# Key projection fed row block by row block, and x and its token rows sent from GpSimd's queue

**Profile.** The page is one execution under the profiler, slowest core; times in us unless marked ns, Lnnn a source line. Parts: engine busy times, 40 slices in busy tenths (PEclk is TensorE's granted clock), DMA queues, the critical chain, the costliest instruction groups (busy, mean ns, idle before and its releaser), DMA issues.

```text
span 1325.9 us, 27603 instructions
## 1 busy us (share of the span) xinstructions
PE 1319.6 (100%) x10156; PEld 1294.4 (98%) x10156; DVE 854.1 (64%) x1313; ACT 632.8 (48%) x921; POOL 113.7 (9%) x163
## 2 busy tenths in 40 slices
PE   9999999999999999999999999999999999999999
PEld 8999999989999999999999999999999999999999
DVE  7768888775666578656554666564656655556664
ACT  7765666688444466434332443333434333344332
POOL 0021001210523112000001000001000001000000
PEclk9999999999999999999999999999999999999999
DMA  9985445755847855765548645447654546754554
GB/s 382 327 249 183 149 146 184 218 168 191 317 156 209 298 179 191 285 206 165 168 161 316 205 157 175 161 165 281 234 173 157 174 159 249 274 160 156 175 166 159
DMA packets 77693, 272.74 MB, mean 206 GB/s; under 512 B 8604, under 2 KB 17644, under 8 KB 75952
## 3 DMA queue, kind: packets, MB, share of 16 engines
q1 hardware_dynamic: 59184, 215.51, 48.0%
q0 software_dynamic: 18304, 56.31, 12.9%
q10 hardware_dynamic: 144, 0.09, 0.0%
HBM read 259.12 MB, written 13.77 MB: 206 GB/s over the span
## 4 chain that ended last, share of the span: by engine, by line
PE 92%; DVE 3%; DMA 2%; ACT 2%; issue 1%; SPq 0%; DVEq 0%; ACTq 0%
PE g L552 87%; PE m L552 4%; DMA raw<-in_stream 2%; DVE wlo L1551 1%; ACT arena L1056 1%; DVE b_lo L1537 0%; ACT whi L1074 0%; DVE arena L1534 0%; DMA arena<-in_memT 0%; DVE arena L1537 0%; PE m L757 0%; PE m L812 0%; PE m L786 0%; DVE a_lo L1537 0%; ACT b_hi L1056 0%
## 5 line engine op out<-in xcount | busy, mean ns | idle before, releaser
L1551 DVE TENSOR_TENSOR wlo<-raw,whi 128x1024 fp32r<-128x1024 f32 x388 | 475.2, 1235 | 304.9 <-ACT whi L1074 288.3
L1074 ACT ACTIVATE whi<-raw 128x1024 fp32r<-128x1024 f32 x388 | 408.7, 1060 | 458.4 <-PE g L552 403.3
L552 PE MATMUL g<-a_hi,whi 128*128 128x288 f32 x1632 | 350.6, 297 | 0.0
L552 PE MATMUL g<-a_lo,whi 128*128 128x288 f32 x1632 | 347.2, 295 | 0.0
L552 PE MATMUL g<-a_hi,wlo 128*128 128x288 f32 x1632 | 346.3, 295 | 0.0
L552 PE MATMUL g<-b_lo,whi 128*128 128x288 f32 x1344 | 288.3, 295 | 0.0
L552 PE MATMUL g<-b_hi,whi 128*128 128x288 f32 x1344 | 288.2, 295 | 0.0
L552 PE MATMUL g<-b_hi,wlo 128*128 128x288 f32 x1344 | 287.0, 295 | 0.0
L552 PEld LDWEIGHTS g<-a_hi,whi 128*128 128x128 f32 x1632 | 260.4, 188 | 4.3 <-issue 3.4
L552 PEld LDWEIGHTS g<-a_lo,whi 128*128 128x128 f32 x1632 | 262.3, 188 | 0.0
L552 PEld LDWEIGHTS g<-a_hi,wlo 128*128 128x128 f32 x1632 | 260.6, 188 | 0.0
(11 more groups left out here) (193 smaller groups left out, 747.3 us busy)
## 6 DMA issues: line engine op xcount, KB each, us to landing
raw<-in_stream SPq DMA_DIRECT2D x388, 512.0 KB, 3.6
arena<-v_scratch POOLq DMA_DIRECT2D x8, 2048.0 KB, 12.5
arena<-in_state_C POOLq DMA_DIRECT2D x16, 512.0 KB, 8.9
arena<-in_kdT POOLq DMA_DIRECT2D x8, 512.0 KB, 9.8
arena<-in_cache_mem_v POOLq DMA_DIRECT2D x8, 512.0 KB, 9.4
out_s_C<-arena POOLq DMA_DIRECT2D x8, 512.0 KB, 4.1
arena<-in_xT SPq DMA_DIRECT2D x4, 576.0 KB, 8.8
arena<-in_memT SPq DMA_DIRECT2D x4, 512.0 KB, 7.1
```

What stands on the lines that cost most here:

```text
L552: return pe.matmul(out, lhsT, rhs, start=start, stop=stop, skip_group_check=True)
L1074: act.activation(whi[:, s], raw[:, s], ACT.Copy).then_inc(sem["hi_done"], 1)
L1551: dve.tensor_tensor(wlo[:, s], raw[:, s], f32(whi[:, s]), SUB).then_inc(sem["chunk_split"], 1)
```

**Timings so far.**

| | before |
|---|---|
| median of 3 runs | 1327.25 us (1326.89 to 1327.65) |
| the profiled execution | 1327.67 us, span 1325.9 us |
| TensorE busy | 1319.6 us, 100% of the span |
| VectorE, ScalarE, GpSimd busy | 854.1, 632.8, 113.7 us |
| share of TensorE in the chain that ended last | 92% |
| DMA moved, first slices of 33 us | 382, 327, 249, 183 GB/s (mean of the span 206) |
| low half of a chunk on VectorE (L1551) | 1235 ns each |
| high half of a chunk on ScalarE (L1074) | 1060 ns each |

**Task.**

```python
def memory_kv(mem, norm_mem, wk, wv, k_norm):
    mn = rms_norm(mem, norm_mem)                                          # 256 memory tokens
    k = rms_norm((mn @ wk).reshape(B, N_MEM, X_HEADS, X_HD), k_norm)      # 2048 -> 512
    v = (mn @ wv).reshape(B, N_MEM, X_HEADS, X_HD)                        # 2048 -> 512
    return k, v

def trunk_layer(x, ...):
    h = rms_norm(x, p['norm_mix'])
    proj = h @ p['w_in']            # qk_m | v_m | o_m | gates | q_a | k_a | v_a
    ...                             # mLSTM and sliding-window heads, w_out
    x = x + cross_attend(rms_norm(x, p['norm_x']), mem_k, mem_v, ...)
    u = rms_norm(x, p['norm_ffn']) @ p['w_up']
    x = x + jnp.square(jax.nn.relu(u)) @ p['w_down']
```

**Patch.** The stream's first eight chunks go by row block: both column halves of 512 rows, then the next rows. The two halves are summed in M[2:4] and G[2:4] side by side and copied out after chunk 7. So two memory tiles are prepared for each chunk, where it was four for each of the first four. x is sent from GpSimd's queue once chunk 0 is used, and x's token rows behind it, once the memory is split. `x_prep` moves to chunks 4 to 9, and all three `x_squares` stand beside chunk 9, ahead of the split of chunk 12. The window's values and two bias tiles are loaded later. The memory's value projection (`mv`) takes the loop order of `first_chunk`.

```diff
-    out = tiles(w["wk_x"][0], every, range(0, XW, CW))
+    out = []
+    for r in every:
+        out += tiles(w["wk_x"][0], (r,), range(0, XW, CW))
...
                 chunk(b, ins["stream"][RING + b], b + 1)
-                load(xT[:, CK * b:CK * b + CK, :], ins["xT"][:, CK * b:CK * b + CK, :], sem["x_in"][b])
...
-                if j == 0:
-                    sp.wait_ge(sem["mem_hi"], 16)
-                    sp.wait_ge(sem["mem_lo"], 16)
-                if 2 <= j < 4:
-                    load(xtok[:, j - 2, :], ins["x_prompt"][0, (j - 2) * P:(j - 1) * P, :], sem["xtok_in"][j - 2])
-                if j == 3:
-                    load(xdec, ins["x_quarters"], sem["xtok_in"][2])
...
-        for kt in range(12, KT):
-            beside[0].append(("mem_prep", kt))
+        for kt in range(8, KT):
+            beside[kt // 2 - 4].append(("mem_prep", kt))
         for kt in range(KT):
-            beside[2 + kt // 2].append(("x_prep", kt))
+            beside[4 + (kt + 1) // 3].append(("x_prep", kt))
         for j in range(3):
-            beside[10 + j].append(("x_squares", j))
+            beside[X_AT].append(("x_squares", j))
...
-                if g <= KVA:
-                    first_chunk(c, 2 * g, 1 if g < KVA else 0, c % 4 == 0, c % 4 == 3, g < KVA, CK * (c % 4), each)
+                if g < KVA:
+                    first_chunk(c, 2 * (c % 2), 1, c < 2, c >= 6, True, CK * (c // 2), ("mem_hi", "mem_lo"),
+                                banks=G[2:4] if c % 2 else M[2:4])
+                elif g == KVA:
+                    first_chunk(c, 2 * g, 0, c % 4 == 0, c % 4 == 3, False, CK * (c % 4), each, banks=G[0:2])
...
-                chunk(CH_MV + n, TL_MV + 2 * (n // 4), 1, n % 4 == 0, n % 4 == 3, True, kt0=CK * (n % 4))
+                first_chunk(CH_MV + n, TL_MV + 2 * (n // 4), 1, n % 4 == 0, n % 4 == 3, True, CK * (n % 4), None)
...
-                for kt in range(CK * c, CK * c + CK):
+                for kt in range(4 * (c > 0) + 2 * (c > 1), 4 + 2 * c):
                     mem_prep(kt)
...
-                split(c + RING - 1)
+                if c != X_AT:
+                    split(c + RING - 1)
                 for what in beside[c]:
                     if what[0] in do:
                         do[what[0]](*what[1:])
+                if c == X_AT:
+                    split(c + RING - 1)
...
+            pool.wait_ge(sem["chunk_used"], 1)
+            for b in range(4):
+                move(xT[:, CK * b:CK * b + CK, :], ins["xT"][:, CK * b:CK * b + CK, :], sem["x_in"][b])
             pool.wait_ge(sem["mem_hi"], 16)
             pool.wait_ge(sem["mem_lo"], 16)
+            for j in range(2):
+                move(xtok[:, j, :], ins["x_prompt"][0, j * P:(j + 1) * P, :], sem["xtok_in"][j])
+            move(xdec, ins["x_quarters"], sem["xtok_in"][2])
...
-            move(vcache, ins["cache_swa_v"][0].rearrange("b w k d -> w b (k d)"), sem["swa_cache"])
...
-            bias_load(0)
-            bias_load(1)
...
+            move(vcache, ins["cache_swa_v"][0].rearrange("b w k d -> w b (k d)"), sem["swa_vals"])
+            bias_load(0)
+            bias_load(1)
```

More of the change, by code:

```diff
@@ L44 @@
 WARM = 6
+X_AT = 9
 EPS = 1e-6
@@ L205 @@
 conv_sig conv_y conv_y0 cp_dma cp_out cst_in par_in dve_once dve_step expo_ready ffn_hi ffn_lo h_fin hi_done
-kd_in km_in kw_ready c_out ms_sum rows_scr_out emx_out m_cp m_num m_hT m_hi m_kT m_lo num_act num_dve
+kd_in km_in kw_ready c_out ms_sum rows_scr_out swa_vals m_cp m_num m_hT m_hi m_kT m_lo num_act num_dve
 m_root m_s r_ready hn_ready h_ss n0_in qin_ready mem_hi mem_lo memkv_out mix_hi mix_lo o_gate pe_once pm_ready pn_out
@@ L581, in chunk, with first_chunk @@
                 m.then_inc(sem["chunk_used"], 1)
-            def first_chunk(c, t, src, first, last, tokens, kt0, each):
+            def first_chunk(c, t, src, first, last, tokens, kt0, each, banks=None):
                 pe.wait_ge(sem["hi_done"], c + 1)
                 s = c % RING
-                if first and t + 1 >= GB:
+                if first and not banks:
                     pe.wait_ge(sem["tile_out"], t + 2 - GB)
@@ L597, in first_chunk @@
                         for j in range(2):
-                            g = G[(t + j) % GB]
+                            g = banks[j] if banks else G[(t + j) % GB]
                             if tokens:
@@ L684, in dec_scores @@
             def dec_scores():
-                pe.wait_ge(sem["swa_cache"], 32)
+                pe.wait_ge(sem["swa_cache"], 16)
                 pe.wait_ge(sem["dve_once"], before["gcols_out"] + 4)
@@ L713, in dec_out @@
                 pe.wait_ge(sem["dve_once"], before["dpn_out"] + 1)
+                pe.wait_ge(sem["swa_vals"], 16)
                 for half in range(2):
@@ L2003, in _ @@
                         do[what[0]](*what[1:])
-                if c % 4 == 3 and c // 4 != KVA or c == 4 * KVA + 4:
-                    q = c // 4 if c % 4 == 3 else KVA
+                if c == X_AT:
+                    split(c + RING - 1)
+                for q in (0, 1) if c == 4 * KVA else (KVA,) if c == 4 * KVA + 4 else (c // 4,) if c > 4 * KVA + 3 and c % 4 == 3 else ():
                     for j in range(2):
@@ L2009, in _ @@
                         else:
-                            dve.wait_ge(sem["chunk_used"], 4 * q + 4)
-                        g, t = G[(2 * q + j) % GB], 2 * q + j
+                            dve.wait_ge(sem["chunk_used"], 4 * q + 4 if q else 4 * KVA - 1)
+                        g, t = G[(2 * q + j) % GB] if q else M[2 + j], 2 * q + j
                         if q < KVA:
```

**Effect.** New time over old: 1.0047, so close to no change.

The changed kernel took 1333.72 us (median of 6 runs, 1332.48 to 1334.29) against 1327.32 us before (1326.89 to 1327.65): a ratio of 1.0047, 95% interval [1.0035, 1.0058], 6.4 us slower. The profiled execution took 1333.87 us, its span is 1332.0 us (1325.9 before). TensorE is busy for 1321.0 us, 99% of the span.

What follows compares the result with a forecast made beforehand. TensorE was taken to bound the kernel; 0.9 us from key chunks and 0.7 us at norm_x made 1.6 us, of which about 1.3 us was kept, giving 1325.9 us, between 1323.9 and 1328.4.

Steps and rivals of the forecast that it cites:

- The step that failed: Before chunk 12: its split was ready about two microseconds before use, squares now ahead of it; nothing given for an earlier stream.
- The tail that I named: Chunk 12: token rows some 5 us late, ScalarE holds its split, TensorE stands about 4 us: 1330 us; slower side 0.09.
- no worth in moving the window's values and two bias tiles: Later loads: worth nothing, as no other wait of TensorE is shown.
- The gains: First 50 us: 0.9 us from key chunks 1 to 3, 0.7 us at norm_x, together 1.6 us at chunk 13.
- The wait for the diagonals that follow the sums of squares: At norm_x: TensorE's 0.7 us wait for the scaled diagonals goes with the squares beside chunk 9.
- as I had reckoned with the sign turned: Around 107 us, TensorE's 0.5 us wait for ScalarE: coming earlier hands back some of the 1.6 us, leaving about 1.3 us.

**Why the prediction was wrong.**

I had forecast 1325.9 us, a small gain within 0.2%; measured were 1333.72 us, 0.47% over the time before.

**The main cause is the order of ScalarE's work beside chunk 9.** The change puts three sums of squares, 4.84 us, ahead of the split of chunk 12 (ScalarE's rounding of these weights to their high half, after which VectorE forms the low half). ScalarE took them in that order: it came to the squares at 40.89 us and began the split at 45.73. TensorE waited 3.62 us for the chunk, and then ran most of it at half clock, which cost another 1.64 us. With the split of chunk 12 alone put back ahead of the squares, the kernel took 1328.52 us instead of 1333.72: 5.2 of the 6.4 us. With the later loads put back too it took 1327.91 us, 0.6 us less, and the last 0.6 us can't be told from the time before (ratio 1.0004 [0.9995, 1.0013]).

**The step that failed.** I wrote that the split of chunk 12 was ready about two microseconds before its use, noted that squares of 1.90 us each now stood ahead of it, and gave no time for it. The two numbers belonged into one sum. Before, the low half of chunk 12 was done at 41.95 us and used from 44.17, a margin of 2.2 us; 4.84 us put in front use that up and leave 2.6 us missing. In the changed kernel the low half was begun at 46.88 us instead of 40.72, 6.16 us later: the squares, and 1.3 us more, as chunk 11's split and the x tiles ahead of them also came later. Less the margin that is 3.9 us, and chunk 12 started 3.99 us later (48.16 against 44.17 us).

**The tail that I named had the right wait and the wrong cause.** I gave 1330 us to the case that the token rows land late and ScalarE holds the split for that. The size of the wait was close (about 4 us named, 3.62 measured), but no row was late: ScalarE went from its last x tile into the first square with no idle time. That the sizes agree is a coincidence. With x and its token rows back on the sync queue the wait was still 3.61 us and the time 1332.28 us; for the 1.4 us gained its trace shows smaller waits behind chunk 12, near 112 and 120 us. And with the split put right, the kernel took 1328.52 us with GpSimd's queue and 1328.53 with the sync queue. From 10 to 24 us the DMA engines moved 410 GB/s before and 409 with two queues. The Trainium skill says in "DMA: Bandwidth & Descriptors", section "Issuing engines are not separate DMA queues", that transfers from several engines interleave on the same 16 DMA engines and that only the issue time is saved. The rates of 410 and 409 GB/s agree.

**The clock was left out of the sum.** In the changed kernel, after TensorE stood for 3.62 us, the granted clock fell from 1.00 to 0.50 for some 3 us, and the 24 matmuls of chunk 12 took 4.92 us instead of 3.28. In the kernels that stood for 0.72 to 0.73 us at that place the granted clock stayed at 1.00. The stall of 3.6 us cost nearly half as much again, and two thirds (2.39 us) in the execution with x back on the sync queue, where the clock fell while TensorE still stood. The Trainium skill, "TensorE: Matmul & The Clock Gate", section "Part 1: The HAM clock gate (the "warmup" mystery)", says that "the default state is throttled, and activity releases the throttle", with two levels, 1.2 and 2.4 GHz. The trace shows these two levels, 0.50 behind the stall and 1.00 again from 53 us on, after the matmuls had begun again at 48.16 us.

**The later loads were not free.** I had seen no worth in moving the window's values and two bias tiles, as no other wait of TensorE was shown. (The trace before has two more, of 1.4 and 0.8 us, but they lie ahead of key chunk 0.) In the changed kernel they go out just ahead of a chunk that ScalarE then waits 3.29 us for, and TensorE waits 1.25 us for copies behind it. With those loads alone put back, that wait is gone from the trace, and the median fell from 1333.72 to 1333.14 us. With the split put right, putting the loads back took the median from 1328.52 to 1327.91 us. The part of the loads is thus 0.6 us by both pairs of medians. The profiled executions differ by more, 1.5 and 1.2 us of span, but they are single ones, and that with the split alone put right was the slowest of its 11 runs.

**The gains came as computed, and were lost again.** From the start of key chunk 1 to the start of chunk 8 it took 19.74 us instead of 20.65, 0.91 us less, as forecast; chunk 0 started 0.23 us later, so 0.67 us was left. The wait for the diagonals that follow the sums of squares went, worth 0.74 us. But in the kernel with the split and the loads put back these 1.4 us still bring nothing: TensorE waits 0.8 us for an x tile in chunk 10 and 0.7 us for chunk 12's low half. The x tile now stands behind the split of chunk 11, for whose weights ScalarE waited 1.75 us; before, it stood behind the split of chunk 10. The low half comes late on VectorE, not on ScalarE: the row-block order brings all four copies of the key sums together (1.8 us from 41.25 us on), ahead of it, where two of them were made at 25.48 us before. I had no term for either. Both causes are read from the trace and were not tried by themselves; nor were the row-block order and the value projection's loop order undone one by one. That kernel started chunk 13 at 51.31 us, 0.67 us later than before, and got most of it back, as I had reckoned with the sign turned: the wait of 0.5 us for ScalarE around 107 us is gone there.

**What to carry to other kernels.**

On an engine that takes its work in the order given, as ScalarE did here, everything put ahead of the step that feeds the bottleneck must fit into that step's margin: read from the trace when the chunk is ready and when it is used, and compare the difference with the sum of what is moved in front. Time won before the place makes the margin smaller by as much. Do this for each engine that feeds the step: here the sum was short on ScalarE by microseconds, and on VectorE by tenths. Where a stall of some microseconds is possible, add what TensorE loses at half clock behind it, from a stretch of a trace that shows it.

**What I had not expected of the hardware.**

A single stall of about 3.6 us lowered TensorE's clock in the traces of all three kernels that had one: the granted clock was 0.50 in stretches behind it. The cost was not the same in each: chunk 12 took 4.92 us in the changed kernel, 4.91 with the loads put back and 5.67 with x back on the sync queue, instead of 3.28 before, so 1.6 to 2.4 us. Every one of the 16 runs of these kernels has a mean granted clock of 0.999 or 0.997, and each of the 33 runs with the split put right has 1.000. Waits of 0.7 to 1.4 us left the clock at 1.00. Nothing between these and 3.6 us was seen.
